# First up-projection units taken tile by tile during the second norm in spans 3 and 4, and the first output tile computed as both halves together

### What does this kernel compute?

```
h   = rmsnorm(x) * g_pre_mix
[u_pool | q | k | v] = h @ w_in                       # 1024 -> 2048
y_pool = pooling_mixer(u_pool) @ w_br_pool
y_sb   = stick_breaking_attention(q, k, v) @ w_br_sb  # 8 heads of 64
[g_pool | g_sb] = sigmoid(h @ w_gate + b_gate)
m   = (g_pool * y_pool + g_sb * y_sb) @ w_out
x   = x + rmsnorm(m) * g_post_mix
h2  = rmsnorm(x) * g_pre_mlp
x   = x + rmsnorm(relu(h2 @ w_up)**2 @ w_down) * g_post_mlp   # 1024 -> 4096 -> 1024
```

### What was edited?

Two parts. In span 3 the first three UP units and in span 4 the first five are computed tile by tile (`up_early`): as soon as one T2 tile has been copied to `H2`, 128-column matmuls of these units for that tile are issued, between the transposes, into the attention's banks. They no longer take `pd` banks; their eviction comes after the last tile. The cost table gives no attention steps to the first four UP units of span 3. In every span the first O tile (`out_first`) runs both column halves over blocks 0 to 5, then block 6, then block 7, in place of one half after the other; its attention steps follow the pair.

```diff
--- before.py
+++ after.py
@@ -67,6 +67,14 @@
 COST = {"T1": 1, "T2": 1, "PM": 1, "BP": 4, "BS": 4, "GA": 6, "GB": 6, "U": 6, "Q": 6, "K": 6, "V": 6, "O": 4, "UP": 8, "DN": 12}
 
 
+EARLY = {2: 3, 3: 5}
+
+
+def early(u):
+
+    return u[0] == "UP" and u[2] < EARLY.get(u[1], 0)
+
+
 BANK = {}
 DONE = {}
 ACTS = {}
@@ -77,6 +85,10 @@
 for _u in UNITS:
     _kind, _p, _i, _j = _u
     _first, _last = (_j % 4 == 0, _j % 4 == 3) if _kind == "DN" else (True, True)
+    if early(_u):
+        _nd, _nv, _nr = _nd + 1, _nv + 1, _nr + 1
+        DONE[_u], ACTS[_u], VECS[_u], RELS[_u] = _nd, _na, _nv, _nr
+        continue
     if _first:
         BANK[_u] = len(FREED)
         FREED.append(None)
@@ -167,7 +179,7 @@
 
 def cost(u):
 
-    return 0 if u[1] == 2 and u[0] in ("O", "T2") else COST.get(u[0], 8)
+    return 0 if u[1] == 2 and (u[0] in ("O", "T2") or u[0] == "UP" and u[2] <= EARLY[2]) else COST.get(u[0], 8)
 
 
 def _slots():
@@ -329,6 +341,8 @@
             return (OTf if i == 4 else YPf)[:, p % 2 * 1024:p % 2 * 1024 + 528]
 
         def bank(u):
+            if early(u):
+                return (PZ + [PO, PT])[u[2]][:].bitcast(F32)
             return PD[BANK[u] % NB][:]
 
         def st(base, i, n=1):
@@ -405,6 +419,8 @@
                     p, hp, q, c, c0 = t["p"], t["hp"], t["q"], t["c"], t["c0"]
                     if n == 0 or STEPS[n - 1]["p"] != p:
                         e.wait_ge(da, ACTS[("K", p, 3, 0)])
+                    if n == SLOTS[AT_U[("T2", 2, 3, 0)]]:
+                        e.wait_ge(dv, VECS[("UP", 2, EARLY[2] - 1, 0)])
                     if n:
                         e.wait_ge(sc_d, 2 * n - 1)
                     for hd in range(2):
@@ -438,9 +454,41 @@
                             i = e.transpose(PT3[:, hd, b * 128:b * 128 + 128], AA[m % 3][:, hd, b * 128:b * 128 + 128], IDN[:])
                     i.then_inc(tr_d, 1)
 
+            def up_early(p, t):
+
+                e.wait_ge(da, ACTS[("T2", p, t, 0)])
+                if t == 0:
+                    e.wait_ge(sc_d, 2 * min(SLOTS[AT_U[("T2", p, 0, 0)]], NST))
+                for f in range(EARLY[p]):
+                    v = ("UP", p, f, 0)
+                    if t == 0 and OPENS[CHUNK_OF[v]] == v:
+                        landed(e, CHUNK_OF[v])
+                    for k in range(8):
+                        i = e.matmul(bank(v)[:, t * 128:(t + 1) * 128], wblk(v, 8 * (f % 4) + k), H2[:, k, t * 128:(t + 1) * 128],
+                                     start=k == 0, stop=k == 7, skip_group_check=True)
+                    if t == 3:
+                        i.then_inc(dmm, 1)
+
+            def out_first(p):
+
+                v = ("O", p, 1, 0)
+                freed(e, v)
+                landed(e, CHUNK_OF[v])
+                for k0, k1 in ((0, 6), (6, 7), (7, 8)):
+                    e.wait_ge(mt_d, 8 * p + k1)
+                    for h in range(2):
+                        for k in range(k0, k1):
+                            i = e.matmul(bank(("O", p, h, 0)), MT[:, k, 0:128], wblk(("O", p, h, 0), 4 * k, 512), start=k == 0, stop=k == 7)
+                        if k1 == 8:
+                            i.then_inc(dmm, 1)
+
             e.wait_ge(s_idn, 16)
             for n, u in enumerate(UNITS):
                 kind, p, a, j = u
+                if early(u) or (kind == "O" and a == 1 and j == 0):
+                    for k in range(SLOTS[n - 1] if n else 0, SLOTS[n]):
+                        attend(k)
+                    continue
                 if kind != "DN" or j % 4 == 0:
                     freed(e, u)
                 if u in CHUNK_OF and OPENS[CHUNK_OF[u]] == u:
@@ -473,13 +521,13 @@
                         e.wait_ge(ot_d, 4 * p + 4)
                     for k in range(4):
                         i = e.matmul(bank(u), wblk(u, (16 if kind == "BP" else 20) + k), src[:, k, :], start=k == 0, stop=k == 3)
+                elif kind == "O" and j == 0:
+                    out_first(p)
                 elif kind == "O":
                     for k in range(8):
-                        if a == 0 and j == 0 and k in (0, 6, 7):
-                            e.wait_ge(mt_d, 8 * p + max(6, k + 1))
                         i = e.matmul(bank(u), MT[:, k, j * 128:(j + 1) * 128], wblk(u, 4 * k, 512), start=k == 0, stop=k == 7)
                 elif kind == "UP":
-                    if a == 0:
+                    if a == EARLY.get(p, 0):
                         e.wait_ge(da, ACTS[("T2", p, 3, 0)])
                     for k in range(8):
                         i = e.matmul(bank(u), wblk(u, 8 * (a % 4) + k), H2[:, k, :], start=k == 0, stop=k == 7)
@@ -489,10 +537,17 @@
                     for f in range(8):
                         i = e.matmul(bank(u), AT[:, 8 * (j % 4) + f, a * 128:(a + 1) * 128], wblk(u, 4 * f, 512),
                                      start=j % 4 == 0 and f == 0, stop=j % 4 == 3 and f == 7)
-                if kind != "DN" or j % 4 == 3:
+                if kind == "O" and j == 0:
+                    pass
+                elif kind != "DN" or j % 4 == 3:
                     i.then_inc(dmm, 1)
                 elif a == 3:
                     i.then_inc(dnc, 1)
+                if kind == "T2" and p in EARLY:
+                    if a:
+                        up_early(p, a - 1)
+                    if a == 3:
+                        up_early(p, 3)
                 for k in range(SLOTS[n - 1] if n else 0, SLOTS[n]):
                     attend(k)
 
```

### Where does the old version spend its time?

How to read it: one execution, slowest core, us unless ns; L and a number is a source line. 1 busy time by engine, 2 the same in 40 slices (tenths; PEclk the granted TensorE clock), 3 DMA queues, 4 the chain that set the end, 5 groups by cost and what they waited for, 6 DMA issues and landing times.

```text
span 1171.1 us, 20241 instructions; the slowest of 8 cores (1161.0 to 1171.1 us)
## 1 busy us (share of the span) xinstructions
PE 1000.9 (85%) x6241; PEld 474.6 (41%) x6352; DVE 681.4 (58%) x873; ACT 593.7 (51%) x1076; POOL 406.4 (35%) x431
## 2 busy tenths in 40 slices
PE   3787886989798787789989989996999979969996
PEld 1243333434344343344444444443444434434442
DVE  2276587849865466478797646755676563244301
ACT  3464654655555554446656545546665643263212
POOL 0034353233344456333333536650234463200003
PEclk9898998999899998899999989997999999979998
DMA  8903697778574837933847283562321414914441
GB/s 180 260 25 82 154 189 147 241 152 170 115 149 104 177 78 224 247 136 109 210 125 194 56 209 119 176 231 89 108 109 73 144 55 154 294 75 144 145 144 72
DMA packets 29864, 171.65 MB, mean 147 GB/s; under 512 B 4288, under 2 KB 4288, under 8 KB 16192
## 3 DMA queue, kind: packets, MB, share of 16 engines
q1 hardware_dynamic: 23184, 129.32, 32.6%
q0 software_dynamic: 6576, 41.03, 21.6%
HBM read 173.62 MB, written 37.75 MB: 180 GB/s over the span
## 4 chain that ended last, share of the span: by engine, by line
PE 54%; DVE 16%; DMA 11%; issue 9%; ACT 6%; POOL 2%; DVEq 1%; POOLq 0%; ACTq 0%; SPq 0%
PE pd L485 15%; PE pd L490 14%; DVE RR L744 6%; PE pd L467 6%; PE pt L438 4%; DMA WS<-w_down 3%; PE pd L480 3%; PE pd L456 3%; PE pd L475 3%; PE pz L412 3%; DMA WS<-w_gb 3%; DMA WS<-w_in 2%; PE po L425 2%; DMA ATB<-x 2%; PE pd L459 2%
## 5 line engine op out<-in xcount | busy, mean ns | idle before, releaser
L744 DVE TENSOR_TENSOR_SCAN RR<-pz,RR,MSK 128x512 f32<-128x512 f32 x192 | 235.6, 1269 | 108.9 <-ACT pz L542 104.9
L850 POOL TENSOR_TENSOR AA<-RR 128x1024 bf16<-128x1024 f32 (+3 forms) x160 | 267.6, 1673 | 6.1 <-POOL RR L837 1.5
L485 PE MATMUL pd<-H,WS 128*128 128x512 bf16 x996 | 232.0, 388 | 13.7 <-ACT H L571 6.4
L490 PE MATMUL pd<-WS,ATB 128*128 128x512 bf16 x988 | 231.7, 387 | 11.3 <-DMA WS<-w_down 9.3
L542 ACT ACTIVATE pz<-pz 128x512 f32<-128x512 f32 (+3 forms) x320 | 151.2, 513 | 121.3 <-PE pz L412 121.2
L485 PEld LDWEIGHTS pd<-H,WS 128*128 128x128 bf16 x1024 | 99.7, 100 | 129.6 <-issue 25.5
L549 ACT ACTIVATE AS<-pt 128x1024 bf16<-128x1024 bf16 (+3 forms) x160 | 143.7, 898 | 16.2 <-PE pt L438 15.7
L490 PEld LDWEIGHTS pd<-WS,ATB 128*128 128x128 bf16 x1024 | 99.2, 99 | 121.8 <-issue 18.9
L803 DVE TENSOR_TENSOR ATB<-pd,HB 128x512 bf16<-128x512 f32 x128 | 87.1, 686 | 99.3 <-ACT HB L607 94.4
L607 ACT ACTIVATE HB<-pd 128x512 f32<-128x512 f32 x128 | 76.5, 598 | 132.4 <-PE pd L485 114.9
L467 PE MATMUL pd<-HT,WS 128*128 128x512 bf16 x499 | 118.7, 389 | 19.2 <-DMA WS<-w_gb 14.2
(11 more groups left out here) (97 smaller groups left out, 939.6 us busy)
## 6 DMA issues: line engine op xcount, KB each, us to landing
WS<-wbf SPq DMA_DIRECT2D x54, 1024.0 KB, 6.1
wbf<-WS SPq DMA_DIRECT2D x22, 1024.0 KB, 11.1
WS<-wbf SPq DMA_DIRECT2D x20, 768.0 KB, 5.9
WS<-w_up POOLq DMA_DIRECT2D x12, 1024.0 KB, 11.1
WS<-w_down POOLq DMA_DIRECT2D x12, 1024.0 KB, 11.8
WS<-w_gb POOLq DMA_DIRECT2D x12, 768.0 KB, 10.3
X<-x SPq DMA_DIRECT2D x16, 512.0 KB, 10.5
out<-X SPq DMA_DIRECT2D x16, 512.0 KB, 8.8
```

What stands on the lines that cost most here:

```text
L485: i = e.matmul(bank(u), wblk(u, 8 * (a % 4) + k), H2[:, k, :], start=k == 0, stop=k == 7)
L490: i = e.matmul(bank(u), AT[:, 8 * (j % 4) + f, a * 128:(a + 1) * 128], wblk(u, 4 * f, 512), start=j % 4 == 0 and f == 0, stop=j % 4 == 3 a ...
L744: e.tensor_tensor_scan(out=r[:, hd, c0 + 1:513], data0=PZ[(2 * n + hd) % 3][:, c0:512], data1=MSK[:, 0:512 - c0], initial=1.0 if t["diag"] ...
L850: e.tensor_tensor(out=AA[n % 3][:, :, c0:512], in0=r[:, :, c0:512], in1=r[:, :, c0 + 1:513], op=ALU.subtract).then_inc(su_d, 1)
```

### How long did it take before?

| | before |
|---|---|
| time, median of three | 1175.47 us |
| the profiled execution | 1172.67 us, span 1171.1 us on the slowest core |
| TensorE matmuls busy | 1000.9 us, 85% of the span |
| VectorE, ScalarE, GpSimd busy | 681.4, 593.7, 406.4 us |
| chain that ended last | PE 54%, DVE 16%, DMA 11%, issue 9%, ACT 6% |
| span 3: TensorE idle ahead of the first O tile's last block | 2.56 us |
| span 3: T2 of the first tile, first UP matmul start at | 806.18 us, 818.08 us |
| span 3: idle ahead of T2 tiles 2, 3, 4 and of UP | 3.28, 2.26, 1.16, 1.64 us |
| span 4: T2 of the first tile, first UP matmul start at | 1035.24 us, 1047.14 us |
| span 4: idle ahead of T2 tiles 2, 3, 4 and of UP | 3.28, 2.17, 1.16, 1.64 us |

### What was expected?

ScalarE was taken to set the pace between output and up projection in spans 3 and 4; about 2.5 us in span 4 and 2.5 to 4 in span 3, partly given back, made about 6 us less: 1168 us, 1160 to 1175.

### Faster or slower?

The edit cost 1.4% of the run time.

The changed kernel takes 1195.47 us, the median of four runs (1186.69 to 1242.51), against 1175.72 us (1171.3 to 1187.86). The ratio is 1.0143, 95% interval 1.0083 to 1.0202. The forecast was 1168 us, within 1160 to 1175. A ratio leaves out the runs in which cores of a die were granted a much lower clock than the others, such as the one of 1242.51 us (0.87 to 0.88 on cores 0 to 3), and none is given where only two runs are left.

What follows compares the result with a forecast made beforehand.

Steps and rivals of the forecast that it cites:

- Spans 1 and 2 were said to gain and lose nothing: Spans 1 and 2, interleaved first O tile: no gain, since there is no wait to cover.
- attention would give back some of span 3's gain: Span 3: of 2.5 to 4 us gained, attention gives some back; no size stated for that part.
- The way to a slower kernel that was named: Steps taken from four span 3 UP units crowd the rest; TensorE waits more for the scan, 8 to 10 us, 1179 us.
- 3.3 - 1.2 - 0.5 = 1.6 us: Span 4: UP starts 3.3 us sooner, less two T2 groups of 0.61 us inside UP and 0.5 for dearer 128-column matmuls.
- 0.9 us in span 4: Span 4: interleaving the first O tile hands ScalarE its second half about 0.9 us sooner, which its chain passes on.
- a wait of 2.56 us: Span 3, first O tile: 2.56 us ahead of the last block, part of a gain of 2.5 to 4 us.
- the 0.98 us wait for the last block: Span 4, first O tile: interleaving both halves covers this 0.98 us wait.
- about 6 us were forecast: Sum over all spans: about 6 us less, from spans 3 and 4; spans 1 and 2 gain nothing.
- the 2.5 to 4 us forecast: Span 3, output projection to up projection: same stretch as span 4, gain 2.5 to 4 us before attention takes some back.
- 0.7 us in place of 2.5: Span 4: 3.3 - 1.2 - 0.5 + 0.9, about 2.5 us gained, all on the path.

### Why was the prediction wrong?

The units are named as in the code: O is the output projection, T2 the transposes of the second norm, UP and DN the up and the down projection. An attention step is a piece of attention work that is placed behind a unit.

**The main cause: the cost table moved attention steps in spans that the early units never touch.** The slot table says how many attention steps follow each unit. Giving no cost to four UP units of span 3 rescales it: from the first O unit of span 1 on, 136 of 528 units get one step more or one less. With that table alone (the new slots), and no other edit, the kernel takes 1183.59 us, 1.1% more than before (0.9 to 1.3%), and shows the changed kernel's waits to the hundredth: 4.24, 2.06 and 2.04 us around span 2's stretch from the first O tile to the first UP unit. The first of them is there on all eight cores, and 0.74 or 0.75 us on every core before and in each of the four versions that keep the old slots there, whatever else they change. That stretch takes 54.7 us before and in those four, 59.7 us with the new slots alone and 60.3 after the whole change. With the old slots up to span 3 and all else changed, the time to the end of span 2's down projection is 727.5 us, where it was 727.9 before, 738.0 with the new slots alone and 742.2 after the change (739.6 without two cores that had a lower clock).

Part of the loss is clock. The mean granted clock, by the median of eight cores, is 0.953 with the new slots alone and 0.957 before. Over 1178 us that is some 5 of the 11.6 us by which the cores at a mean clock of 0.945 or more are longer (1176.6 for 1165.0), as an estimate and at most, because time at the lower clock in which TensorE waits costs nothing.

**Spans 1 and 2 were said to gain and lose nothing. This step failed.** It looked at what the tile and the early units do there and not at the slot table, which is built over all spans. Up to the end of span 2 the kernel lost about 14 us (about 12 without the two cores of lower clock), and span 2's stretch from first O tile to first UP unit went from 54.7 to 60.3 us.

**The moved steps were taken to be a matter of load: attention would give back some of span 3's gain.** It is a matter of place as well. The steps between first O and first UP of span 2 are as many as before. But one had stood behind the last transpose, where TensorE waits for ScalarE's copy in any case, and cost almost nothing there. Moved ahead, it leaves that wait open (2.04 us for 0.59). Putting just this step back, in the kernel with the new slots, brought the wait back to 0.59 us and the stretch from 59.7 to 58.3 us. The rest is read from the timelines and was not put back step by step: another step went in front of a normalisation on VectorE, whose transposes then waited 4.24 us for 0.74 (from the end of span 1's down projection to span 2's first O tile it is not longer for that, 75.6 us for 78.0 on core 7, but the clock fell behind the wait), and in span 1 a step came in front of the last copy on ScalarE, and the wait grew from 2.04 to 4.03 us.

**The way to a slower kernel that was named, a few more waits for the scan at 8 to 10 us in all, for 1179 us, was right in origin, near in size and mostly wrong in kind.** The moved slots alone cost 10.8 us by the medians of the runs (1183.59 for 1172.75). But the waits for the scan make up little of it: over the kernel they are 37.4 us in 26 waits with the new slots alone and 34.4 in 26 before, on core 7. In span 2's stretch after the change they grew by 2.0 of 5.0 us. The rest is copies and normalisations that come late, and matmuls at a lower clock behind the waits: after 4.24 us of idling 16 matmuls took 6.17 us for 3.62, at a granted clock of 0.57 for 1.00. The Trainium skill (TensorE: Matmul & The Clock Gate, "What's actually happening") says that the throttled state is the default and that activity releases it; the trace agrees here, with 0.57 behind the wait and 1.00 in the stretch that follows (522.2 to 528.0 us).

**The early units in span 4 were expected to save 3.3 - 1.2 - 0.5 = 1.6 us. The net was about right, its terms were too large.** UP began 2.5 us sooner and not 3.3, by the median of eight cores (8.98 us behind the first T2 tile for 11.52); the forecast had read the start before from a core on which it came after 11.90. The first five units, with two transposes between them now, took 11.6 us with the early units alone and 12.1 after the whole change, for 10.5 before (the median of the six cores whose trace has all their records), so 1.2 to 1.6 us more and not 1.7. That the net came out is in part luck, since the two errors partly cancel. The 128-column matmuls were a smaller part of that than forecast: at full clock they start 0.056 us apart and 512-column ones 0.216, so the 160 of five units cost 0.3 us more and not 0.5. The Trainium skill (TensorE: Matmul & The Clock Gate, "Wait — 56ns, not 53.3ns?") gives 55.6 ns from start to start for 128 columns at full clock and 215.7 ns for 512; the trace agrees, with 24 of 128 columns from 1053.98 to 1055.32 us, 55.8 ns each. With the early units alone the time from the end of span 3's DN to the end of the kernel's last matmul is 181.1 us for 183.1.

**The interleaved first tile was expected to give 0.9 us in span 4, and in span 3 to cover a wait of 2.56 us. In span 4 it costs.** It covers the 0.98 us wait for the last block but asks for the second half of the output weights and for a second bank before its first matmul, and starts 1.78 us late for the weights. Alone it makes the end of span 3's DN to span 4's first UP 71.7 us for 71.0. In span 3 it starts 1.5 us later and saves 2.3, so about 0.8 us stay.

**The gain that was aimed at exists against the kernel with the same slots, and is smaller.** From the end of span 2's down projection on, the whole change takes 425.5 us for 429.2 with the new slots alone, 3.7 us less, where about 6 us were forecast (from 1175.47 us that is 1169.5 and not 1168). In span 3 it is 3.3 us, within the 2.5 to 4 us forecast; in span 4 0.7 us in place of 2.5. The moved slots cost about 3.3 us in the same part (429.2 for 425.9) and about 10 before it (738.0 for 727.9). No version that was run beats the kernel before: with the old slots the whole change takes 1177.02 us (0.3 to 0.6% more), the early units alone 1175.7 (0.1% less to 0.7% more), and with the tile alone the cores at 0.945 or more are 3.3 us longer.

What stays open: no run has the early units in span 3 with steps placed well on both sides. With two steps held back behind them, these ran back to back and the span took 6 us more; with the old and the new slot table joined at span 3, 6 us went at the seam. How much of the 739.6 us up to the end of span 2 is chance is not settled either: two runs of the same program up to there differ by 4 us.

### What carries over to other kernels?

A table that spreads work over the whole program makes every local edit a global one. List the units whose place changes before pricing the change, and hold the places outside the edited stretch fixed. A piece of filler is worth most behind the last instruction ahead of a wait that comes in any case, and is dear ahead of the instruction that ends one. Taking a second operand earlier to hide one wait makes its bank and its transfer due earlier; check when they come.

### What did the runs show that was not expected?

That the place of one step is worth 1.4 us, with as many steps in the stretch as before. That the same wait of 2.06 us for the scan is dear on one core and cheap on another of the same execution: in the kernel with the new slots alone core 7 was granted 0.56 behind it (558.6 to 562.4 us; 8 transposes in 1.03 us, the next 8 matmuls in 3.12), and core 3 1.00 (0.62 and 1.89 us). Core 3 had lost more further up, where 16 O matmuls took 6.19 us for 4.55 on core 7, and over the whole stretch the eight cores agree within 0.6 us (59.5 to 60.1); so the price of a wait behind which the clock falls can't be read from one wait on one core. And that pairs of cores (0 and 1, 4 and 5, 6 and 7) were granted 0.93 or 0.94 in three of four runs of the kernel with the interleaved tile alone, while the other pair of their die stayed near 0.95, which makes a ratio of times by the slowest core read 1.0122 where the cores at 0.945 or more differ by 0.3%. The kernel before has such runs too (cores 6 and 7 at 0.933 in one).
